# Norm gains of the Q, K and V weights: from a GpSimd multiplication to the high and low splits, block by block

**Profiler page.** One profiled execution on the slowest core, in us unless ns is written; L12 is line 12 of the kernel. 1 busy time (PEld: TensorE's weight loads), 2 busy tenths in 40 slices (PEclk: granted clock), 3 DMA queues, 4 the chain that ended last, 5 costly groups with the idle time before them and its releaser, 6 DMA issues.

```text
span 2744.0 us, 39702 instructions
## 1 busy us (share of the span) xinstructions
PE 2696.2 (98%) x16935; PEld 2634.5 (96%) x16935; DVE 1412.3 (51%) x1962; ACT 842.6 (31%) x1291; POOL 146.2 (5%) x104
## 2 busy tenths in 40 slices
PE   8999999999999999999999999899999999999998
PEld 8999999999999999989999999799999999999998
DVE  6877254244244244457777777855443433442444
ACT  6766221121111111334555445443211111111121
POOL 1000200000000000220000000202000000000000
PEclk9999999999999999999999999999999999999999
DMA  3112111111111111133333333211111111111112
GB/s 133 46 39 94 58 47 40 55 47 40 48 47 42 53 47 35 52 93 92 89 96 98 97 94 98 67 39 55 47 37 57 40 43 52 47 43 52 47 38 81
DMA packets 92050, 166.26 MB, mean 61 GB/s; under 512 B 18146, under 2 KB 55234, under 8 KB 91746
## 3 DMA queue, kind: packets, MB, share of 16 engines
q1 hardware_dynamic: 91874, 163.72, 19.2%
HBM read 141.60 MB, written 13.70 MB: 57 GB/s over the span
## 4 chain that ended last, share of the span: by engine, by line
PE 92%; DVE 4%; ACT 2%; issue 1%; SPq 1%; DMA 0%; DVEq 0%; ACTq 0%
PE psum L420 70%; PE psum L1224 8%; PE psum L1338 2%; PE psum L1368 2%; PE psum L1298 2%; PE psum L1271 2%; PE psum L1311 1%; PE psum L1253 1%; DVE PTL L1810 1%; DVE SB L1792 1%; ACT PTH L1008 0%; DVE QHL L1742 0%; DVE X L1942 0%; PE psum L1088 0%; SPq L593 0%
## 5 line engine op out<-in xcount | busy, mean ns | idle before, releaser
L398 ACT ACTIVATE WH<-WR 128x1024 fp32r<-128x1024 f32 (+2 forms) x221 | 216.2, 978 | 1025.1 <-PE psum L420 972.0
L420 PE MATMUL psum<-XH,WH 128*128 128x352 f32 x2376 | 515.2, 325 | 3.5 <-DVE WL L411 3.5
L420 PE MATMUL psum<-XH,WL 128*128 128x352 f32 x2376 | 512.9, 323 | 0.0
L420 PE MATMUL psum<-XL,WH 128*128 128x352 f32 x2376 | 512.4, 324 | 0.0
L420 PEld LDWEIGHTS psum<-XH,WH 128*128 128x128 f32 x2376 | 405.4, 189 | 4.0 <-DVE WL L411 3.6
L420 PEld LDWEIGHTS psum<-XH,WL 128*128 128x128 f32 x2376 | 408.8, 188 | 0.0
L420 PEld LDWEIGHTS psum<-XL,WH 128*128 128x128 f32 x2376 | 404.2, 188 | 0.0
L1657 DVE TENSOR_TENSOR X<-psum,X 128x1056 f32<-128x1056 f32 x63 | 79.2, 1258 | 371.1 <-PE psum L420 371.1
L411 DVE TENSOR_TENSOR WL<-WR,WH 128x1024 fp32r<-128x1024 f32 (+2 forms) x221 | 246.6, 1116 | 11.2 <-ACT WH L398 11.1
L420 PE MATMUL psum<-FYH,WH 128*128 128x352 f32 x1134 | 245.3, 324 | 0.0
L420 PE MATMUL psum<-FYH,WL 128*128 128x352 f32 x1134 | 244.4, 323 | 0.0
(11 more groups left out here) (269 smaller groups left out, 3769.8 us busy)
## 6 DMA issues: line engine op xcount, KB each, us to landing
WR<-in_wfi SPq DMA_DIRECT2D x96, 512.0 KB, 3.5
WR<-in_wfo SPq DMA_DIRECT2D x64, 384.0 KB, 3.1
WR<-in_wa SPq DMA_DIRECT2D x24, 512.0 KB, 3.5
WR<-in_wqkv SPq DMA_DIRECT2D x24, 512.0 KB, 4.1
X<-in_xT SPq DMA_DIRECT2D x16, 528.0 KB, 5.4
CC<-in_ck SPq DMA_DIRECT2D x128, 64.0 KB, 1.8
CC<-in_cv SPq DMA_DIRECT2D x128, 64.0 KB, 1.9
out_k<-KS SPq DMA_DIRECT2D x8, 528.0 KB, 2.7
```

The lines of the kernel that those rows point to most:

```text
L398: nc.scalar.activation(WH[:, par, 0:n], WR[:, par, 0:n], ACT.Copy).then_inc(w_hi, 1)
L420: mm = nc.tensor.matmul(psum[0:m, 3 * slot + c, 0:CH], w, x[:, k, c * CH:(c + 1) * CH], start=(k == 0 and part == 0), stop=(k == nk - 1 an ...
```

**Timings so far.**

| What | us |
|---|---|
| Median of 3 runs | 2746.04 (2746.01 to 2747.72) |
| Profiled execution, its time / its span | 2745.79 / 2744.0 |
| Busy in the span: TensorE, VectorE, ScalarE, GpSimd | 2696.2, 1412.3, 842.6, 146.2 |
| Busy from 1370 to 1440 us (attention): the same four | 69.54, 50.67, 36.13, 6.68 |
| Granted TensorE clock there | 1.00 |
| GpSimd's gain multiplications (25), busy / mean of one | 47.0 / 1.878 |
| A low split of a 64x1024 query tile, at 1453.69 / at 1415.54 us | 1.22 / 1.75 |

**Reference program.**

```python
def rmsnorm(x, g):
    y = x * rsqrt(mean(x * x, axis=-1) + EPS)
    return y * g                       # g: one factor per input channel

h  = rmsnorm(x, norm_kv_g);  k, v, logf = split(h @ w_kv)
hq = rmsnorm(x, norm_b_g);   q = hq @ w_q
s  = q @ k.T * scale + F[t] - F[s]     # per head, causal
x  = x + (softmax(s) @ v) @ w_o
```

**Change tried.** For all gained tiles from the second pair on (20 of them), GpSimd no longer multiplies. ScalarE makes the high part with eight activations of 128x128, each with its block's column of factors as the scale; VectorE makes the low part with eight operations (WR * g) - WH of 128x128. The semaphores count the last of the eight. The gate's tile and the tiles of the first pair and of the second pair's Q keep GpSimd's multiplication.

```diff
+        def gain_of(J):
+            return 3 if (J - J_QKV) % 3 == 0 else 2
...
         def hi_weights(act, first, per=0, step=0):
...
+            if J > J_QKV + 3 and gained:
+                act.wait_ge(raw_ld[par], 16 * (first // 2 + 1 + per // 2 * step))
+                wait(act, job_done, J - 1)
+                for k in range(KT):
+                    rows = slice(k * P, (k + 1) * P)
+                    scaled_row = nc.scalar.activation(WH[:, par, rows], WR[:, par, rows], ACT.Copy,
+                                                      scale=gains[:, gain_of(J), k:k + 1])
+                scaled_row.then_inc(w_hi, 1)
+                return
             if gained:
                 act.wait_ge(w_gained, J - J_FG + 1)
...
         def lo_weights(dve, first, per=0, step=0):
...
+            J, par, (n, gained) = first + per * step, first % 2, shape_of(first)
             dve.wait_ge(w_hi, J + 1)
+            if J > J_QKV + 3 and gained:
+                for k in range(KT):
+                    rows = slice(k * P, (k + 1) * P)
+                    low = nc.vector.scalar_tensor_tensor(WL[:, par, rows], WR[:, par, rows],
+                                                         gains[:, gain_of(J), k:k + 1],
+                                                         WH[:, par, rows].bitcast(F32), ALU.mult, ALU.subtract)
+                low.then_inc(w_ready, 1)
+                return
...
             def pair(c, t):
...
                 for g in range(NPG):
                     nc.gpsimd.memset(PTX[g], 0.0).then_inc(ptx_zero, 1)
-                for r in (4, 5, 6):
-                    if J_QKV + 3 * c + r < J_O:
-                        gain(J_QKV + 3 * c + r, 6, t)
```

More of the change, by code:

```diff
@@ L404, in lo_weights @@
                 return
-            J, par, (n, _) = first + per * step, first % 2, shape_of(first)
+            J, par, (n, gained) = first + per * step, first % 2, shape_of(first)
             dve.wait_ge(w_hi, J + 1)
+            if J > J_QKV + 3 and gained:
[6 more added lines that the diff above has]
+                return
             if first == J_FG:
```

**Forecast.** TensorE was taken to bound the kernel in the attention. About 0.5 us added and 0.5 us returned per pair left 0 to 0.3 us in each of seven pairs, 0 to 2 us; taking 1 us gave 2747.0 us, range 2743.5 to 2752.

**After the run.** The edit cost 0.93% of the run time.

The kernel takes 2770.53 us (median of 4 runs, 2768.26 to 2771.44) against 2746.03: 0.93% slower, ratio 1.0093, 95% interval 1.0079 to 1.0106. That is 24.5 us, and outside the predicted range. The profiled execution took 2770.9 us, its span is 2769.1 us.

The account below looks back on a forecast made before the run.

Parts of the forecast that it names:

- TensorE bounds the attention and is idle for only a few us there: Attention, 1230 to 1740 us: TensorE bounds the kernel, busy 506.3 of 510 us.
- ceiling of 11.1 us: Attention: the transposes' waits for VectorE's low split of the probabilities, 7.4 + 3.7 us, the most the change could give back.
- A multiplication on GpSimd lengthens a subtraction on VectorE that overlaps it: Chain of slots 7 to 11: subtraction 1.75 us overlapped, 1.22 without; if overlap is the reason, 0.5 us per pair returns.
- Eight blocks hold either engine 0.5 us longer: 20 weight tiles' splits: eight blocks hold VectorE about 1.7 us, 0.5 more; ScalarE about as much; 10 us more each.
- The weights are needed some four slots later, so the longer splits hardly reach TensorE: Attention: new weights are needed some four slots of 3 us after their split, so TensorE sees little of 10 us per engine.
- Only the slots 7 to 11 end in a wait: Head pair: only these slots run back to back on VectorE and end in a TensorE wait, 0.29 us in one pair.
- The way to the slower side that the prediction named: Dense chain: engines lose 1.2 us or more per tile, TensorE gets some 1.2 for 7 to 14 tiles; near 2757; slower 0.14.

**Why the prediction was wrong.**

**What made the kernel slower.** The eight small operations of a split are each handed over only when all eight are done, and the next engine in line waits for them in its own order of work. In slot 14 of a pair of heads ScalarE now needs 2.44 us for the high part instead of 1.05; VectorE stands for 1.28 us until it is there and then works 2.19 us instead of 1.22. The split of the probabilities comes behind that in VectorE's queue, late by 2.34 us, and TensorE waits 1.85 us for it, in six of the eight pairs; behind slot 7 a delay of the same kind leaves 0.79 us of waiting in seven pairs. When the low operation of a block was made to wait for its own high block only, with every operation kept, the kernel took 2749.58 us, 4.4 us above the kernel before, where the change as it stands is 24.5 us above it: 20.1 us of the loss are that hand-over, with what it sets off. Against a kernel with no multiplication at all (2741.42 us) 8.2 us remain with that hand-over by block; the longer work of the small operations makes the probabilities late by less, and the weight loads' waits for them grow from 3.2 to 10.4 us.

**Step by step.** The prediction of 2747.0 us rested on five steps.

1. *TensorE bounds the attention and is idle for only a few us there: right.* It also held that little could be won, and the 3.8 us that came back with GpSimd's multiplications left out fit that. But its ceiling of 11.1 us counts the same waits twice, as the weight loads' (7.4) and as the matmuls' (3.7); TensorE's idle time there is the 3.7 us (510 less 506.3).

2. *A multiplication on GpSimd lengthens a subtraction on VectorE that overlaps it: right.* The subtraction's mean fell from 1.555 to 1.220 us with the change; where VectorE came to it earlier in the multiplication, with the high split alone in blocks, it rose to 2.25 us. In the two overlaps looked at the subtraction ended at the same distance behind the multiplication: at 1417.29 after 1416.21 us (1.75 us long), and at 1423.40 after 1422.33 us (2.25 us long). The Trainium skill, in "SBUF — State Buffer", section "SBUF: two separate sides", says that GpSimd and an operation of VectorE with two inputs in that memory lock a common pair of ports for a whole instruction, so that the other waits. The trace agrees: most of the subtraction's usual 1.22 us, 1.08 and 1.07 us of it, came after the multiplication's end.

3. *Eight blocks hold either engine 0.5 us longer: mis-sized.* VectorE's eight took 2.19 us (0.97 longer), ScalarE's 2.44 (1.39 longer). The price was read from an operation of another kind, which reads from the accumulator memory, has no factor per partition, and was followed after 0.20 us. The blocks here follow each other after (2.19 - 0.35) / 7 = 0.26 and (2.44 - 0.39) / 7 = 0.29 us. The Trainium skill, in "VectorE: DVE Perf Modes", section "The TRN2 errata — SBUF-src ops pay a fixed extra latency per instruction", gives a fixed number of cycles per instruction (224 on ScalarE, 58 on VectorE) and one more per element; for 128 elements that is an estimate of 0.29 us on ScalarE and of 0.19 us on VectorE. The trace agrees on ScalarE (0.29) and not on VectorE (0.26).

4. *The weights are needed some four slots later, so the longer splits hardly reach TensorE: this step failed, and it is the one that decides.* It asked when TensorE needs the weights, and not what stands behind the split in VectorE's queue. No wait of TensorE for the weights is among the waits after; all the new ones are for the probabilities. And it added the two engines' delays as if each ran by itself, where they stand in a row: in slot 14, 1.28 us of waiting and 0.97 of work. For a place with room the step would have been right: with the change made only for the tiles of slots 1 and 2, behind which VectorE idles about 3 us, the kernel took 2745.57 us, as before. Made only for the tiles of slots 13 and 14 it took 2756.38, 12.0 us more.

5. *Only the slots 7 to 11 end in a wait: wrong.* That was a reading of one chain of the kernel before. Slot 14 had no wait there, but not much slack either: it turned a delay of 2.34 us into a wait of 1.85 us, and with the hand-over by block a delay of 0.98 us into one of 0.48 us, which makes the slack 0.5 us both times. Behind slot 7 a wait did come, of 0.79 us; in slot 11 the 0.29 us went, as GpSimd no longer multiplied.

The way to the slower side that the prediction named (both engines lose 1.2 us or more per tile, and a dense chain hands it on) is near to what happened, at the wrong slot and with too little: it did not have the wait for the whole tile, and nothing on the clock.

**The account.** From 1230 to 1765 us the weight loads of TensorE wait 17.8 us longer for the probabilities (25.2 against 7.4). The granted clock falls to 0.50 four times, each time right after the wait behind slot 14; in the attention of the kernel before it had been 1.00 throughout; a pair with a fall takes 78.0 us and one without 76.6, so four falls cost about 5.5 us. Together that is 23.3 of the 25.1 us between the two spans; the rest isn't assigned. The clock's share was not taken away by itself; it went together with the wait.

**What to carry to other kernels.**

A small operation that is off the critical path still stands in its engine's queue: ask what comes right behind it there, and for whom. When one instruction becomes eight, price them from the same kind of operation on the same memory, add up both engines if one waits for all eight of the other, and hand over piece by piece. Look for the slack at each place where the operation stands; the same change was free in one slot and cost 2 us a time in another.

**What the runs showed of the hardware.**

After a wait of TensorE of 1.85 us between dense matmuls, with matmuls again without a break behind it, the granted clock fell from 2.4 to 1.2 GHz for some 3.4 us, but not every time: in four of six pairs with the whole change and in two of six with only the tiles of slots 13 and 14. After the six waits of 0.88 us with the high split alone in blocks it never fell.

A subtraction on VectorE of two operands outside the accumulator memory took 1.22 us alone, and 1.75 and 2.25 us where it began 0.67 and 1.18 us before the end of a multiplication on GpSimd.
